# A fourth slot for expert weights in the space of the residual, and result stores on ScalarE's queue

## What was changed

A fourth slot is laid over tiles 0 to 3 of `xr` (gate and up) and over the first two rows of `lnr` (down). It may be filled once x1 has been stored and transposed. As that overwrites `xr`, the first four tiles are loaded again from x1 in DRAM after the last gate and up products. VectorE's scaling of `xr` by alpha, which was spread over the first five experts, comes after the last expert and waits for the reload. SyncE's queue has no result stores any more; ScalarE issues each of them, and the down weights of expert e-1 are now loaded after the gate and up weights of expert e.

```diff
-WS = 3
+WS = 4
...
-        gate_up_at = (spare, raw_start, spare + 16384)
-        down_at = (o_start, raw_start + 16384, raw_start + 24576)
+        gate_up_at = (spare, raw_start, spare + 16384, mixer_end)
+        down_at = (o_start, raw_start + 16384, raw_start + 24576, mixer_end + 20480)
...
             expert_down(2)
-
-            def store_y(e):
-                sp.wait_ge(m_yc, e + 1)
-                sp.dma_start(ys_v[e, 0], ysb[0:CAP, e % 2, :]).then_inc(m_ys[e % 2], 16)
+            sp.wait_ge(s_x1d, 16 * NT)
+            sp.wait_ge(s_tx, 2 * NT)
+            expert_gate_up(3)
+            expert_down(3)
 
             for e in range(WS, NX):
                 sp.wait_ge(m_gu, e - WS + 1)
                 expert_gate_up(e)
-                if e >= WS + 1:
-                    store_y(e - WS - 1)
-                sp.wait_ge(m_y, e - WS + 1)
-                expert_down(e)
-            for e in range(NX - WS - 1, NX):
-                store_y(e)
+                if e > WS:
+                    sp.wait_ge(m_y, e - WS)
+                    expert_down(e - 1)
+            sp.wait_ge(m_y, NX - WS)
+            expert_down(NX - 1)
+            sp.wait_ge(m_gu, NX)
+            sp.dma_start(xr[:, 0:4, :], x1_d[0:TP].rearrange("(i p) d -> p i d", p=P)).then_inc(s_xr, 16)
...
+            def store_y(e):
+
+                act.wait_ge(m_yc, e + 1)
+                act.dma_start(ys_v[e, 0], ysb[0:CAP, e % 2, :]).then_inc(m_ys[e % 2], 16)
+
...
                 if e >= 1:
                     for f in range(2):
                         down_high(e - 1, f)
+                if e >= 2:
+                    store_y(e - 2)
                 if e + 1 < NX:
                     for n in range(2):
                         gate_up_high(e + 1, n)
...
             for e in (NX - 2, NX - 1):
                 result_copy(e)
+                store_y(e)
...
-                if e < NT:
-                    if e == 0:
-                        dve.wait_ge(s_x1d, 16 * NT)
-                    dve.tensor_scalar(xr[:, e, :], xr[:, e, :], ALPHA, None, ALU.mult).then_inc(s_dg, 1)
             for f in range(2):
                 down_low(NX - 1, f)
             hidden_low(NX - 1)
+            dve.wait_ge(s_xr, 112)
+            for i in range(NT):
+                r = ROWS[i]
+                dve.tensor_scalar(xr[0:r, i, :], xr[0:r, i, :], ALPHA, None, ALU.mult).then_inc(s_dg, 1)
...
                 if i == 0:
+                    dve.wait_ge(s_dg, NT)
                     dve.wait_ge(s_yg[0], 32)
```

## The program it belongs to

```python
alpha = (2 * DEPTH) ** 0.25
x1 = layer_norm(alpha * x + token_mixer(x), ln1_g, ln1_b)
for each expert e:                              # 16 experts, F = 256
    h = silu(x1 @ w_gate[e]) * (x1 @ w_up[e])   # 1024 -> 256, twice
    y += (h * combine[:, e]) @ w_down[e]        # 256 -> 1024
x2 = layer_norm(alpha * x1 + y, ln2_g, ln2_b)
```

## The kernel as it stood

| | before |
|---|---|
| time, median of 3 runs | 819.32 us (818.86 to 822.15) |
| the profiled execution | 816.84 us, span 814.7 us |
| TensorE matmul busy | 735.3 us, 90% |
| VectorE busy | 556.6 us, 68% |
| ScalarE busy | 391.4 us, 48% |
| bytes moved by DMA | 129.85 MB |
| experts, from first to last gate and up products | 600 to 762 us |

### Profiler output for the unedited kernel

How to read it: one execution, slowest core, us unless ns; L and a number is a source line. 1 busy time by engine, 2 the same in 40 slices (tenths; PEclk the granted TensorE clock), 3 DMA queues, 4 the chain that set the end, 5 groups by cost and what they waited for, 6 DMA issues and landing times.

```text
span 814.7 us, 13268 instructions
## 1 busy us (share of the span) xinstructions
PE 735.3 (90%) x5221; PEld 635.3 (78%) x5221; DVE 556.6 (68%) x1027; ACT 391.4 (48%) x651; POOL 42.6 (5%) x39
## 2 busy tenths in 40 slices
PE   5999999999999999798899999999559989898784
PEld 5989999999998999676678999987537767676531
DVE  3244967888743887998753566565869888788537
ACT  4347752559327232344555523111347877688502
POOL 0000000000000000000000000000010111010064
PEclk8999999999999999999999999999669999999977
DMA  7333123120432342324110791840638999999263
GB/s 230 112 111 96 61 55 97 50 90 4 145 108 82 102 140 62 109 65 142 56 42 16 267 348 53 243 159 27 219 100 279 380 382 389 388 367 382 69 232 116
DMA packets 94878, 129.85 MB, mean 159 GB/s; under 512 B 10656, under 2 KB 77216, under 8 KB 94816
## 3 DMA queue, kind: packets, MB, share of 16 engines
q1 hardware_dynamic: 89152, 112.22, 40.9%
q0 software_dynamic: 3360, 12.06, 4.3%
q10 hardware_dynamic: 2304, 4.72, 1.5%
HBM read 109.03 MB, written 19.81 MB: 158 GB/s over the span
## 4 chain that ended last, share of the span: by engine, by line
PE 68%; DVE 13%; issue 7%; ACT 6%; DMA 5%; SPq 0%; POOL 0%; ACTq 0%; DVEq 0%; POOLq 0%
PE pp L824 26%; PE pw L1166 12%; PE pp L1022 5%; PE pp L1189 5%; PE pp L804 3%; PE pw L882 2%; ACT w_hi L1258 2%; DVE w_lo L1703 2%; PE pp L1152 2%; PE pw L991 1%; PE pw L1057 1%; DVE Lm L1892 1%; DMA xtok<-in_x_prompt_dram 1%; PE pw L1230 1%; PE pp L780 1%
## 5 line engine op out<-in xcount | busy, mean ns | idle before, releaser
L824 PE MATMUL pp<-x_hi,w_hi 128*128 128x288 f32 (+1 forms) x608 | 188.1, 309 | 2.6 <-DVE w_lo L1703 1.2
L824 PE MATMUL pp<-x_lo,w_hi 128*128 128x288 f32 (+1 forms) x608 | 179.8, 296 | 0.0
L824 PE MATMUL pp<-x_hi,w_lo 128*128 128x288 f32 (+1 forms) x608 | 179.6, 295 | 0.0
L824 PEld LDWEIGHTS pp<-x_hi,w_hi 128*128 128x128 f32 (+1 forms) x608 | 115.0, 189 | 10.4 <-issue 7.4
L824 PEld LDWEIGHTS pp<-x_lo,w_hi 128*128 128x128 f32 (+1 forms) x608 | 114.1, 188 | 0.2
L824 PEld LDWEIGHTS pp<-x_hi,w_lo 128*128 128x128 f32 (+1 forms) x608 | 113.9, 187 | 0.0
L1703 DVE TENSOR_TENSOR w_lo<-w_raw,w_hi 128x2048 fp32r<-128x2048 f32 (+1 forms) x30 | 67.1, 2236 | 42.6 <-ACT w_hi L1258 42.4
L2145 DVE TENSOR_TENSOR glo<-wgu,ghi 128x1024 fp32r<-128x1024 f32 x64 | 76.8, 1220 | 18.6 <-ACT ghi L1534 18.4
L1534 ACT ACTIVATE ghi<-wgu 128x1024 fp32r<-128x1024 f32 x64 | 65.6, 1053 | 21.6 <-DMA wgu<-in_w_up_dram 21.6
L1166 PE MATMUL pw<-ghi,xTh 128*112 128x512 f32 x128 | 52.9, 413 | 14.7 <-issue 14.7
L1258 ACT ACTIVATE w_hi<-w_raw 128x2048 fp32r<-128x2048 f32 (+1 forms) x30 | 56.0, 1865 | 5.2 <-ACT gring L1294 4.1
(11 more groups left out here) (339 smaller groups left out, 1608.7 us busy)
## 6 DMA issues: line engine op xcount, KB each, us to landing
w_raw<-in_w_in_dram SPq DMA_DIRECT2D x23, 1024.0 KB, 5.4
wgu<-in_w_gate_dram SPq DMA_DIRECT2D x16, 1024.0 KB, 11.6
wgu<-in_w_up_dram SPq DMA_DIRECT2D x16, 1024.0 KB, 14.1
wd<-in_w_down_dram SPq DMA_DIRECT2D x16, 1024.0 KB, 9.3
ys_d<-ysb SPq DMA_DIRECT2D x16, 448.0 KB, 11.5
gates_d<-gring ACTq DMA_DIRECT2D x16, 288.0 KB, 2.1
w_raw<-in_w_out_dram SPq DMA_DIRECT2D x4, 1024.0 KB, 6.9
gates_early<-gates_d SPq DMA_DIRECT2D x4, 576.0 KB, 4.5
```

Source lines behind the costliest of these rows:

```text
L824: mm = pe.matmul(pp[0:wide, b, 0:HT], lw, rx, start=(k == 0 and y == 0), stop=(k == last and y == 2))
```

## Expected

The prediction took weight transfers to bound the experts' loop, an estimated 10.3 us per expert against TensorE's 9.53. Its sum was 819.3 - 11.8 + 1 + 1 = 809.5 us, range 805 to 817.

## Timing with the edit

Change in run time: -0.97%.

The changed kernel takes 810.17 us (median of 12 runs, 807.45 to 816.57) against 819.22 us before; the ratio is 0.9903, 95% interval 0.9885 to 0.992. It is faster by 1.0%, 9 us. The profiled execution took 807.45 us, span 805.5 us. It was the quickest of the twelve, so the profile shows somewhat less waiting than a usual run has.

What follows compares the result with a forecast made beforehand.

Steps and rivals of the forecast that it cites:

- Nearly all of the 11.8 us go: Experts' loop, 620.50 to 756.15 us: thirteen steps took 135.65 us instead of 123.9; nearly all 11.8 us lost would go.
- The two costs, 1 us each: ScalarE issuing fourteen stores inside the loop, 1 us in all; reload and scaling in the tail, another 1 us.
- 3.15 MB, some 8 us, leave the crowded stretch: Fourth expert's weights come before 607 us, in the half idle stretch, taking 8 us at 394 GB/s from the full-transfer stretch.
- the deeper queue: Experts' loop: every later load starts one expert earlier, giving the backlog, about 0.8 us per expert, three periods to hide in.
- SyncE no longer waits to issue stores: Experts' loop: SyncE would no longer wait between loads to issue result stores; no size given.
- The way to 850 us: Experts' loop: ScalarE's store issues held up, 3.1 us for each of fourteen experts, 43 us; chance of slower 0.12.

## Looking back

### Why the prediction was right, and which terms were not

The prediction was right: 809.5 us against 810.17 measured, and faster. The main cause is as predicted. The experts' loop waited for weights, and the fourth slot took most of that wait away: in the changed kernel with the slot alone taken out the time is 818.53 us against 817.77 for the kernel before in the same runs (ratio 1.0013, 0.9992 to 1.0033), so without the slot nothing is gained. ScalarE's wait for the up weights fell from 21.6 to 3.8 us. The slot could do so only with the rest of the change: alone it takes the wait for weights to 0.0 us, but puts 15.7 us of waiting for result stores in its place. The Trainium skill, Perfetto Trace Analysis, section "Optimization Strategy", says of a gap that repeats on the engine that should be saturated that it can mean too few buffers for the next tile. The trace agrees: nine of the thirteen steps between experts took 10.2 to 11.5 us before instead of 9.5, and one of thirteen, 11.7 us, after.

**"Nearly all of the 11.8 us go."** So much was lost in the thirteen steps from the third expert to the last. In the profiled run, the quickest, 9.7 us went, and 1.6 of these were TensorE's clock, lowered over one expert's products after a wait (7.34 us instead of 5.8, granted clock 0.77), which the prediction counted as waiting with the rest. The remaining 2.1 us are one late expert near the end, whose up weights took 18.2 us; that the backlog had grown to there fits, but is not shown. This term was 2 us too large in the quickest run; by the medians the whole change gained 9.05 us.

**The two costs, 1 us each,** for ScalarE's issues of the stores and for the reload of the residual with its scaling. Both are nil. ScalarE's issue of a store took 0.33 us inside an idle time that is 0.70 us before and after. The reload took 8.5 us where 5.3 were reckoned, yet with the scaling it ended 0.2 us before the last result store let TensorE go on, and from the last expert's start to the end it is 58.6 us in both kernels. The 2 us allowed in vain made up, by luck, for the 2 us that stayed: the total is nearer than its terms.

**"3.15 MB, some 8 us, leave the crowded stretch."** The weights of the fourth expert did come early (3.2 MB more are across by 607 us), but this is the step that was mis-sized. With the slot filled only after the first expert, the kernel takes 813.17 us (0.9945 against 0.9903 for the change), so the early filling is worth 0.4%, 3.4 us. Half and more of the slot's worth is depth: a load may wait in the queue for one expert more, and the transfers use the room from 607 to 640 us either way (367 GB/s with the late filling, 306 with the early). The prediction named the deeper queue but gave it no term.

**What the sum left out: the queue that loads and stores share.** The prediction spoke of every later load starting one expert earlier, as if the slot did that, and had no term for when a result store lands. With the slot alone, stores and order of loads as before, the kernel takes 814.58 us, about a third of the gain (0.9964). ScalarE then waits 0.0 us for weights but 15.7 us for stores to land, as there are two result buffers and a store stands in SyncE's queue behind loads. The gate and up loads too go out 4.0 us after their slot is free, as they stand behind a down load that waits for a down product. A free slot is of full use only when the queue that fills it isn't held by another wait, and when nothing else that the step needs stands in that queue behind the loads.

**"SyncE no longer waits to issue stores", as a help.** In time it is not shown. With four slots, the new order and the stores back on SyncE's queue the time is 811.09 us, and the interval (0.9896 to 0.9955) overlaps that of the change. The trace shows a help of another kind: not SyncE, but ScalarE's result copies are spared 8.8 us of waiting for stores.

**The way to 850 us,** ScalarE's issues held up by 3.81 us each as SyncE's were, did not come. SyncE's 3.81 us went with its own queue, full of loads; ScalarE's queue held only stores, and an issue took 0.33 us. But moving the stores does have a price that no term held: in the kernel before, that move alone makes 824.95 us (1.0077, 1.0049 to 1.0105). Stores land in 6.8 us instead of 11.8 and gate weights in 13.5 instead of 11.7. The Trainium skill, DMA: Bandwidth & Descriptors, section "Queues, rings and completion order", has each DMA engine take turns between the queues that have work for it; the landing times agree. In its profiled execution, the slowest of five, 5.5 of the 9.6 us that the experts' loop lost beyond the kernel before were TensorE's clock, lowered behind waits (7.1 us against 1.6). The new order hides that price even with three slots (818.53 us).

### What to carry to other kernels

When a loop waits for loads at full transfer rate, count the bytes that can be across before the crowded stretch begins, and look at both limits on them: a free buffer, and a queue whose next entry isn't waiting for a later event. The buffer alone gave about a third of what it gave with the loads' new order and the stores' own queue. When one buffer has been added, look for the next that the loop now waits for; here it was the two result buffers, held by stores that stood behind loads. Before a store gets a queue of its own, ask whom it will run beside: in one queue behind urgent loads it costs them nothing but lands late, on its own queue it lands early and the loads later, and only slack in the loads hides that.

### What the runs showed of the hardware

Moving the result stores to a second queue did not add any transfer rate: 360 GB/s from 640 to 735 us with the stores alone moved, 384 before. The Trainium skill, DMA: Bandwidth & Descriptors, section "Rules for kernel authors", says that spreading transfers over issuing engines doesn't help bandwidth; here the rate agrees, and the kernel was 0.8% slower. Of the 9.6 us that its profiled execution, the slowest of five, lost in the experts' loop beyond the kernel before, 5.5 us are TensorE's clock: four experts' products, each behind a wait of 2.2 to 4.6 us, took 7.1 to 8.5 us instead of 5.8, at a granted clock of 0.65 to 0.79 instead of 1.00 (of the two levels, 1.2 and 2.4 GHz, a part at the lower). In the kernel before one did. Whether the stores' share of the transfers explains the rest is not settled: issuing the stores later gave back less than half of the loss (821.99 us), with intervals that overlap.

So a wait for weights can cost more than its length, but not each does: a wait of 2.7 us in the same run left the next products at 5.8 us.

The issue of a load takes 0.37 to 0.6 us when SyncE's queue is short, and up to 7.3 us in the crowded stretch of the changed kernel. ScalarE's issues stayed at 0.32 to 0.38 us throughout, under the same full transfers. A store on SyncE's queue, with four slots and the new order, took 0.34 and 0.36 us before 640 us, and 3.5 to 7.2 us from 641 to 727 us. So the hold-up goes with the queue that is full, not with the DMA engines being busy.
